# GpSimd makes the weight remainders of 32 expert blocks, VectorE only the one-hot rows

## The edit

The remainders of the 32 blocks move from VectorE's loop to a loop on GpSimd at the end of its program. GpSimd waits for ScalarE's rounding (`hi_ready`) and for the remainder before (`lo_ready`), then subtracts. VectorE waits for the last of them before it makes the first remainder of its own again.

```diff
@@ block.gpsimd, at its end
+            with pool.Fori(0, AHEAD_TABLE // 4) as i:
+                for j in range(4):
+                    q = E0 + ROUTES_AT[1] + j + 1
+                    r = q % NR
+                    pool.wait_ge(S("hi_ready"), q + 4 * i + 1)
+                    pool.wait_ge(S("lo_ready"), q + 4 * i)
+                    G.tensor_tensor(out=lo[:, r, :], in0=raw[:, r, :], in1=hi[:, r, :].bitcast(F32), op=ALU.subtract
+                                    ).then_inc(S("lo_ready"), 1)
+
@@ block.vector
                         tt(hot[:, j % 2, 1], K("iota").unsqueeze(1).to_broadcast([P, 4, NKEY]),
                            rT[:, 1, bass.ds(32 * i + 4 * j, 4)].unsqueeze(2).to_broadcast([P, 4, NKEY]), ALU.is_equal
                            ).then_inc(S("hot_ready"), 1)
-                        if j % 2:
-                            q = E0 + ROUTES_AT[1] + j // 2 + 1
-                            remainder(q + 4 * i, q % NR)
                 if g0 == 0:
                     routes_T(1)
+            dve.wait_ge(S("lo_ready"), EB + 1)
             remainder(EB + 1, (EB + 1) % NR)
```

## The program it belongs to

```python
def peer_ffn(h, wq, subkeys, u, v):
    ...
    top_s, pos = lax.top_k(cand, PEER_TOPK)
    idx = jnp.take_along_axis(cand_idx, pos, axis=-1)
    w = jax.nn.softmax(top_s, axis=-1)

    def chunk(args):
        x_c, idx_c, w_c = args
        act = jax.nn.gelu(jnp.einsum('cd,chkd->chk', x_c, u[idx_c]).astype(jnp.float32), approximate=False)
        coef = (w_c * act).astype(v.dtype)
        return jnp.einsum('chk,chkd->cd', coef, v[idx_c])
    ...
```

## Where the time went without the edit

| | |
|---|---|
| median of 3 runs | 1513.39 us (1511.88 to 1515.64) |
| profiled execution | 1517.02 us, its span 1514.9 us |
| TensorE, VectorE, ScalarE, GpSimd busy over the span | 97%, 77%, 55%, 1% |
| busy in 927 to 1072 us (table stage): TensorE, VectorE, ScalarE, GpSimd | 145.00, 138.21, 102.37, 0.00 us of 145.00 |
| granted TensorE clock in that stretch | 1.00 |

### Its profile

The page is one execution under the profiler, slowest core; times in us unless marked ns, Lnnn a source line. Parts: engine busy times, 40 slices in busy tenths (PEclk is TensorE's granted clock), DMA queues, the critical chain, the costliest instruction groups (busy, mean ns, idle before and its releaser), DMA issues.

```text
span 1514.9 us, 29663 instructions
## 1 busy us (share of the span) xinstructions
PE 1473.6 (97%) x9912; PEld 1350.5 (89%) x9912; DVE 1169.3 (77%) x2228; ACT 830.6 (55%) x1213; POOL 20.0 (1%) x25
## 2 busy tenths in 40 slices
PE   7999989999999999999999999999999999999997
PEld 6989878999889888879999999999888888889997
DVE  4868667888477757776699999999888888876665
ACT  7635566665464475655666665777533333344443
POOL 0000000000021000000000000000000000000000
PEclk9999999999999999999999999999999999999999
DMA  7453534655545532456576775444677777765553
GB/s 280 146 173 107 167 112 137 195 175 190 195 127 181 183 95 68 127 168 233 179 231 214 230 221 174 139 141 140 214 241 241 242 242 242 241 204 191 183 192 138
DMA packets 97780, 276.37 MB, mean 182 GB/s; under 512 B 10792, under 2 KB 37288, under 8 KB 97196
## 3 DMA queue, kind: packets, MB, share of 16 engines
q1 hardware_dynamic: 65952, 240.54, 49.8%
q10 hardware_dynamic: 31756, 34.88, 6.6%
HBM read 260.16 MB, written 16.26 MB: 182 GB/s over the span
## 4 chain that ended last, share of the span: by engine, by line
PE 87%; DVE 7%; ACT 3%; issue 2%; DMA 1%; ACTq 0%; DVEq 0%
PE acc L1243 8%; PE acc L1246 8%; PE acc L1247 8%; PE ring L557 6%; PE ring L561 6%; PE ring L560 6%; PE acc L1164 5%; PE acc L1168 5%; PE acc L1169 5%; PE acc L557 4%; PE acc L561 4%; PE acc L560 4%; PE ring L1206 4%; PE ring L1228 2%; PE ring L1227 2%
## 5 line engine op out<-in xcount | busy, mean ns | idle before, releaser
L1331 ACT ACTIVATE sb_halves<-sb_raw 128x1024 fp32r<-128x1024 f32 x450 | 473.0, 1061 | 386.9 <-PE acc L1243 164.8
L1920 DVE TENSOR_TENSOR sb_halves<-sb_raw,sb_halves 128x1024 fp32r<-128x1024 f32 x450 | 545.3, 1227 | 129.7 <-ACT sb_halves L1331 125.9
L1164 PE MATMUL acc<-sb_XH,sb_halves 128*128 128x256 f32 x800 | 232.0, 290 | 1.5 <-DVE sb_halves L1920 1.5
L1169 PE MATMUL acc<-sb_XH,sb_halves 128*128 128x256 f32 x800 | 226.2, 283 | 0.0
L1168 PE MATMUL acc<-sb_XL,sb_halves 128*128 128x256 f32 x800 | 226.1, 283 | 0.0
L1243 PE MATMUL acc<-sb_halves,sb_coefh 128*128 128x512 f32 x512 | 199.6, 390 | 1.4 <-DVE sb_coefl L2566 1.4
L1246 PE MATMUL acc<-sb_halves,sb_coefh 128*128 128x512 f32 x512 | 199.5, 390 | 0.0
L1247 PE MATMUL acc<-sb_halves,sb_coefl 128*128 128x512 f32 x512 | 199.2, 389 | 0.0
L557 PE MATMUL ring<-sb_XH,sb_halves 128*128 128x256 f32 x632 | 180.1, 285 | 1.3 <-DVE sb_halves L1920 1.0
L560 PE MATMUL ring<-sb_XL,sb_halves 128*128 128x256 f32 x632 | 178.8, 283 | 0.0
L561 PE MATMUL ring<-sb_XH,sb_halves 128*128 128x256 f32 x632 | 178.8, 283 | 0.0
(11 more groups left out here) (404 smaller groups left out, 2646.5 us busy)
## 6 DMA issues: line engine op xcount, KB each, us to landing
sb_raw<-wstream SPq DMA_DIRECT2D x450, 512.0 KB, 3.6
ahead<-sb_early ACTq DMA_DIRECT2D x100, 128.0 KB, 2.3
sb_area<-ahead ACTq DMA_DIRECT2D x98, 128.0 KB, 3.3
sb_area<-gains ACTq DMA_DIRECT2D x4, 512.0 KB, 4.7
sb_area<-consts SPq DMA_DIRECT2D x1, 1782.0 KB, 13.6
sb_area<-mem ACTq DMA_DIRECT2D x1, 1024.0 KB, 11.6
relvec<-relrow ACTq DMA_DIRECT2D x1, 1024.0 KB
sb_area<-keys ACTq DMA_DIRECT2D x1, 1024.0 KB, 7.7
```

The lines of the kernel that those rows point to most:

```text
L1164: ins = mm(o, w[0], XH[:, c, :], start=c == 0, stop=False)
L1169: ins = mm(o, w[1], XH[:, c, :], start=False, stop=c == KC - 1)
L1331: A(hi[:, r, :], raw[:, r, :], ACT.Copy).then_inc(S("hi_ready"), 1)
L1920: tt(lo[:, r, :], raw[:, r, :], hi[:, r, :].bitcast(F32), ALU.subtract).then_inc(S("lo_ready"), 1)
```

## On the chip

The edit cost 1.7% of the run time.

The changed kernel took 1538.94 us (median of 4 runs, 1536.82 to 1541.09) against 1512.72 us for the kernel before in the same comparison: a ratio of 1.0167, 95% interval 1.0152 to 1.0181, 26 us slower. The granted TensorE clock is 0.992 in the profiles of both.

A forecast was written before the change was run, and what follows sets the result against it. TensorE paced the table stage; VectorE taking turns with GpSimd would bound it: 3.3 us plus 2.1 to 2.3 plus 0.15 a block, about 1.0 us more than 4.68, 33 us over 32 blocks. Predicted 1546 us, range 1518 to 1566.

The forecast's parts named there:

- Taking the remainder off VectorE gains nothing: Table stage: TensorE sets the pace, so removing VectorE's 1.22 us remainder gains 0 us by itself.
- GpSimd and VectorE take turns by whole instructions: Table stage: with two SBUF operands on GpSimd, each instruction waits until the other engine's whole instruction is over.
- The masks are among those held: Table stage: one-SBUF-operand masks presumably read twice as wide by GpSimd's path, so all VectorE work there takes turns.
- The price of a block: Table stage: a block takes 5.55 to 5.75 us in place of 4.68, about 1.0 us more, times 32 is 33 us.
- The sum's own terms: Per table-stage block: VectorE without remainder about 3.3 us, GpSimd subtraction 2.1 to 2.3 us, hand-overs 0.15 us.
- hand-over: Table stage: 0.15 us a block added for the hand-overs between VectorE and GpSimd.
- The way to no change: Table stage: masks do not share GpSimd's path, its 2.1 us overlap, time stays 1513 us; within 0.3% chance 0.15.

## Afterwards

### Why the prediction was right

The change moved 32 remainders (subtractions of 128x1024 fp32) from VectorE to GpSimd. The main cause of the 26 us that this cost: while GpSimd subtracts with two SBUF operands, VectorE's next mask is held until it is done. (A mask is the instruction that writes one weighted one-hot row, with one SBUF tensor, the iota, and two pointers. The comparison is the one that writes four unweighted one-hot rows, with two SBUF operands.) TensorE then waits for the one-hot rows. A mask took 580 ns on average where it had taken 342, and with the masks' tensor moved to PSUM, all of GpSimd's work unchanged, the kernel took 1514.5 us in place of 1538.9, with 1513.0 for the kernel before.

- **Taking the remainder off VectorE gains nothing: right.** With the 32 subtractions left out altogether, so that neither engine made them, the kernel took 1512.3 us against 1513.0 (ratio 1.0004, interval 0.9991 to 1.0016), and VectorE waited 36.0 us for TensorE in the table stage in place of 7.1. Before the change VectorE was 95% busy there (138.21 of 145.00 us) and still not what set the pace.
- **GpSimd and VectorE take turns by whole instructions: right.** Beside a subtraction of 2.38 us four masks took 3.05 us, elsewhere 1.10. In the whole table stage each of the 32 subtractions held exactly one mask, which ended 0.08 or 0.09 us after it. With only the masks' tensor in PSUM, a comparison in SBUF took 1.60 us beside GpSimd and 0.68 otherwise, and a subtraction that began during a comparison took 2.78 us, not 2.39; in the changed kernel such subtractions took up to 3.05 us. The Trainium skill says the same in "SBUF — State Buffer", section "SBUF: two separate sides": the port pair that the two engines share is an exclusive lock for the whole instruction, for a VectorE instruction in a two-port mode, or with two SBUF inputs against a GpSimd instruction that reads SBUF. The traces here agree.
- **The masks are among those held: right, and the step on which all hung.** It was argued from two durations, a pointer multiply of 512 elements at 483 ns from SBUF and 749 ns from PSUM. With only the comparison's tensor in PSUM the kernel still took 1532.2 us (ratio 1.0119), with only the masks' 1514.5 (1.0007, interval 0.9998 to 1.0017). So the masks must be held for the loss to appear, and alone they cost 19 of the 26 us. The other 7 us fit the comparison's part in the turns: it makes subtractions wait (up to 3.05 us in place of 2.39) and, while it reads SBUF, does not pass beside them. That a mask is held because it reads twice as wide stays inferred from the durations: moving its tensor to PSUM ended the wide reading and the holding together.
- **The price of a block was too high.** Forecast: about 1.0 us more, 33 us in all; measured 0.75 us a block, 24.1 us in the trace. The sum's own terms give 0.87 to 1.07 us a block, 28 to 34 us and so 1541 to 1547 us, with the predicted 1546 near the upper end; the measured 1538.9 us lies just below them and inside the stated range of 1518 to 1566. GpSimd's subtraction was put at 2.1 to 2.3 us and is 2.39 us alone, so that term was too small. But VectorE was held for less than the whole subtraction: (580 - 342) ns x 252 masks is 60.0 us, over 31 subtractions 1.94 us each, where 2.25 to 2.45 us had been added (the subtraction and 0.15 us of hand-over). In one case that the timeline shows, the subtraction began 0.19 us before VectorE wanted a mask, and that mask took 2.28 us, 1.94 more than usual, ending 0.08 us after the subtraction: the first part of it passed while VectorE had nothing to do, and no hand-over came on top. In all 32 cases the record also leaves a mask's own 0.34 us overlapping GpSimd's last 0.25 us; whether that last part no longer blocks, or only the recorded end is late, was not tried. Checked as a sum: 1.94 added, 1.13 for the remainder taken away (a second remainder in a row added that much), and 0.07 for VectorE's waiting, 7.6 us in 31 blocks before and 5.4 us in 31.5 after, leave 0.74 us a block, 24 us for 32. Two errors worked against each other here, which is luck: the subtraction was put too low, and the rest of the holding too high.
- **For the size of a subtraction** the Trainium skill gives 4497 ns for a two-operand GpSimd add of 2048 fp32 elements ("GPSIMD Engine Reference", section "Elementwise — side-by-side cycle accounting"). Half of it, as an estimate, is 2.25 us; 2.39 us was measured here.
- **The way to no change** (masks not held, 1513 us) did not happen, but its arithmetic was right: once the masks read PSUM, the time was 1514.5 us, with the comparison still held by 0.41 us on average (1099 against 685 ns; half of them were held, the others were not).

Late remainders are no part of it. In the changed kernel TensorE waited 16.1 us in the stage for one-hot rows and not for any remainder, and a remainder was ready 2.7 us on average after ScalarE had rounded its piece, where it had been 5.7 us; and with both one-hot instructions on PSUM, GpSimd made every remainder as before and nothing was lost. Nor did GpSimd slow SBUF for all: ScalarE's rounding of a piece, from SBUF to SBUF, took 1072 ns before and after.

### What to carry to other kernels

Before work is moved from VectorE to GpSimd, ask which VectorE instructions will run beside it and where their operands lie: in this kernel those with two SBUF operands, and the masks, whose one SBUF tensor is read faster than the same from PSUM, were held until GpSimd's two-operand subtraction was done, and the two engines then added up nearly as one. Here 1.1 us of VectorE's work became 1.9 us of being held. A short instruction can be freed by one operand in PSUM (342 became 399 ns here and 24 us came back), but if another engine sets the pace anyway, as the run without the subtractions shows, moving the work has nothing to win.

### What was not expected of the hardware

- A held instruction costs less than the instruction that holds it: 1.94 us on average for a GpSimd subtraction of 2.39 us. The held mask ended 0.08 or 0.09 us after the subtraction, all 32 times, though by itself it takes 0.34 us.
- Being held is harmless up to the free time of the engine. With only the masks' tensor in PSUM half of the comparisons were held, by 25 us in all in a stretch of 145 us; VectorE was busy for 143.0 of 145.0 us and the kernel was not measurably slower (1514.5 against 1513.0 us, ratio 1.0007, interval 0.9998 to 1.0017).
- Two-operand GpSimd work on 128x1024 fp32 takes 2.39 us, 2.3 times its one-operand copy of 8x1024 (1.04 us).
